# A hybrid decoder trunk: other issue orders in the norm loops, the gated-FFN epilogue and the norms behind each FFN

### What is the reference?

```python
def rmsnorm(x, g):
    y = x * lax.rsqrt(jnp.mean(x * x, axis=-1, keepdims=True) + 1e-6)
    return y * g

def conv_ffn(h, w_up, dw_w, dw_b, w_down):
    u = causal_dwconv(h @ w_up, dw_w) + dw_b          # 3 taps
    gt, v = jnp.split(u, 2, axis=-1)
    return (jax.nn.silu(gt) * v) @ w_down

for i in range(4):
    ...
    h = rmsnorm(x, norm_pre_mix[i]) * (1.0 + sc_m) + sh_m
    y = mixer(h)         # A: GLU, conv of 31 taps, LayerNorm, silu, matmul; B: pooling; C: gated short conv
    x = x + gt_m * rmsnorm(y, norm_post_mix[i])
    h = rmsnorm(x, norm_pre_ffn[i]) * (1.0 + sc_f) + sh_f
    y = conv_ffn(h, f_up_w[i], f_dw_w[i], f_dw_b[i], f_down_w[i])
    x = x + gt_f * rmsnorm(y, norm_post_ffn[i])
```

### What was edited?

Four places issue the same instructions in another order. In `post_norm`, the multiply by `rstd` (p1) of chunk kc+2 is issued between the residual update (p2) of chunk kc and that of kc+1, where before the two of one chunk stood side by side. `ln_apply` of mixer A does the same with its first multiply (q1) and the two operations behind it (q2). In the up-projection of the FFN, the two halves (gate and value) take turns over the two remaining taps. Behind the FFN, the norms of the three sub-tiles are issued as post 0, post 1, pre 0, post 2, pre 1, pre 2, with buffer sets 0, 1, 0, 1, 0, 1; before it was post 0, pre 0, post 1, pre 1, post 2, pre 2 with sets 0, 1, 0, 1, 0, 1.

```diff
     def post_norm(i, which, n, par):
         rms_stats(ybuf, "y", n, par)
         c0 = n * NT
-        for kc in range(KC):
-            t = ntmp()
-            tt(PN_ENG, tmpf[t][:, 0:NT], ybuf[:, kc, c0:c0 + NT], rstd_t[par][:, :], ALU.mult,
-               [("y", kc, n), ("rstd", par)], [("tmp", t)])
+        tl = {}
+
+        def p1(kc):
+            tl[kc] = ntmp()
+            tt(PN_ENG, tmpf[tl[kc]][:, 0:NT], ybuf[:, kc, c0:c0 + NT], rstd_t[par][:, :], ALU.mult,
+               [("y", kc, n), ("rstd", par)], [("tmp", tl[kc])])
+
+        def p2(kc):
+            t = tl[kc]
             stt(xres[:, kc, c0:c0 + NT], tmpf[t][:, 0:NT], LV(i, which, kc), xres[:, kc, c0:c0 + NT],
                 ALU.mult, ALU.add, [("tmp", t), ("lvec", i, which // 3 * 2 + 1), ("x", kc, n)], [("x", kc, n)])
+        p1(0)
+        p1(1)
+        for kc in range(KC):
+            p2(kc)
+            if kc + 2 < KC:
+                p1(kc + 2)
...
     def ffn(i, vc, after_y):
...
-                    for half, b in ((0, bg_), (1, bv_)):
+                    hb_ = ((0, bg_), (1, bv_))
+                    for half, b in hb_:
                         ch = half * NPAIR + j
                         t = ntmp()
-                        w = lambda k, ch=ch: vecs[:, fdw + k * 44 + ch: fdw + k * 44 + ch + 1]
+                        res.append(t)
                         act(tmpf[t][:, 0:NT], ps[b][:, 2:NT + 2], AF.Identity, [("ps", b), ("vecs",)], [("tmp", t)],
-                            scale=w(2), bias=vecs[:, fdb + ch: fdb + ch + 1])
-                        stt(tmpf[t][:, 0:NT], ps[b][:, 1:NT + 1], w(1), tmpf[t][:, 0:NT], ALU.mult, ALU.add,
-                            [("ps", b), ("vecs",), ("tmp", t)], [("tmp", t)])
-                        stt(tmpf[t][:, 0:NT], ps[b][:, 0:NT], w(0), tmpf[t][:, 0:NT], ALU.mult, ALU.add,
-                            [("ps", b), ("vecs",), ("tmp", t)], [("tmp", t)])
-                        res.append(t)
+                            scale=vecs[:, fdw + 2 * 44 + ch: fdw + 2 * 44 + ch + 1], bias=vecs[:, fdb + ch: fdb + ch + 1])
+                    for tap in (1, 0):
+                        for half, b in hb_:
+                            ch = half * NPAIR + j
+                            t = res[half]
+                            stt(tmpf[t][:, 0:NT], ps[b][:, tap:NT + tap], vecs[:, fdw + tap * 44 + ch: fdw + tap * 44 + ch + 1],
+                                tmpf[t][:, 0:NT], ALU.mult, ALU.add, [("ps", b), ("vecs",), ("tmp", t)], [("tmp", t)])
...
-        for n in range(NSUB):
-            after_y(n)
+        after_y()
...
-            def after_ffn(n, i=i):
-                post_norm(i, 5, n, 0)
-                if i + 1 < cfg.nlayers:
-                    pre_norm_mixer(i + 1, n, 1)
+            def after_ffn(i=i):
+                nxt = i + 1 < cfg.nlayers
+                post_norm(i, 5, 0, 0)
+                post_norm(i, 5, 1, 1)
+                if nxt:
+                    pre_norm_mixer(i + 1, 0, 0)
+                post_norm(i, 5, 2, 1)
+                if nxt:
+                    pre_norm_mixer(i + 1, 1, 0)
+                    pre_norm_mixer(i + 1, 2, 1)
```

More of the change, by code:

```diff
@@ L768, in ln_apply, with q1, q2 @@
             par = n % 2
[L769 to L772, removed]
+            tl = {}
+            def q1(kc):
+                tl[kc] = ntmp()
+                tt("dve", tmpf[tl[kc]][:, 0:NT], u2[:, kc, c0:c0 + NT], rstd_t[par][:, :], ALU.mult,
+                   [("y", kc, n), ("rstd", par)], [("tmp", tl[kc])])
+            def q2(kc):
+                t1 = tl[kc]
                 tt(PN_ENG, tmpf[t1][:, 0:NT], tmpf[t1][:, 0:NT], nmr_t[par][:, :], ALU.add,
@@ L776, in ln_apply @@
                     [("h", kc, n)], scale=V(f"alg{slot}", 1, kc), bias=V(f"alb{slot}", 1, kc))
+            q1(0)
+            q1(1)
+            for kc in range(KC):
+                q2(kc)
+                if kc + 2 < KC:
+                    q1(kc + 2)
         def pw2(n):
```

### What does the profiler show before the change?

How to read it: one execution, slowest core, us unless ns; L and a number is a source line. 1 busy time by engine, 2 the same in 40 slices (tenths; PEclk the granted TensorE clock), 3 DMA queues, 4 the chain that set the end, 5 groups by cost and what they waited for, 6 DMA issues and landing times.

```text
span 5430.1 us, 71202 instructions; the slowest of 8 cores (5422.6 to 5430.1 us)
## 1 busy us (share of the span) xinstructions
PE 3773.8 (69%) x21968; PEld 2201.8 (41%) x21968; DVE 2938.4 (54%) x5676; ACT 1958.1 (36%) x3097; POOL 835.8 (15%) x1141
## 2 busy tenths in 40 slices
PE   3983895168946788593893956951694879496697
PEld 2541452035523454252462533530352435253354
DVE  2345555653555535545664446656765566544666
ACT  2124442133333333215543134531452355213552
POOL 1100331022300222000230001310230023000131
PEclk8996897579968898796996977975896989697798
DMA  6430542035412453010342101420242224110142
GB/s 153 109 90 16 134 93 38 0 83 126 98 30 41 113 116 64 8 28 12 49 72 74 22 14 32 69 41 0 33 68 37 44 42 68 32 22 14 28 69 61
DMA packets 93857, 304.72 MB, mean 56 GB/s; under 512 B 11012, under 2 KB 11140, under 8 KB 93488
## 3 DMA queue, kind: packets, MB, share of 16 engines
q0 software_dynamic: 87696, 281.58, 27.5%
q1 hardware_dynamic: 5792, 18.59, 1.0%
HBM read 472.62 MB, written 8.39 MB: 89 GB/s over the span
## 4 chain that ended last, share of the span: by engine, by line
PE 59%; DVE 22%; ACT 11%; issue 5%; DMA 2%; DVEq 0%; POOL 0%; ACTq 0%; POOLq 0%; SPq 0%
PE ps L320 59%; DVE tmpf L326 8%; ACT sqb L496 4%; DVE xres L329 4%; DVE rstd L503 4%; DVE tmpf L329 3%; ACT hb L323 2%; ACT tmpf L323 2%; ACT sd L323 1%; DMA arena<-xin 1%; DMA mslot<-modw 1%; ACT modrow L338 1%; DVE rstd L761 1%; ACT L323 1%; DVEq L162 0%
## 5 line engine op out<-in xcount | busy, mean ns | idle before, releaser
L320 PE MATMUL ps<-hb,wslot 128*128 128x372 bf16 (+2 forms) x11904 | 2065.2, 333 | 17.6 <-ACT hb L323 6.6
L329 DVE SCALAR_TENSOR_TENSOR tmpf<-ps,vecs_sb,tmpf 128x370 f32<-128x370 f32 x2112 | 1232.4, 601 | 744.2 <-ACT tmpf L323 602.9
L320 PEld LDWEIGHTS ps<-hb,wslot 128*128 128x128 bf16 x11904 | 1167.7, 100 | 855.9 <-issue 186.0
L320 PE MATMUL ps<-sqb,onesm 128*128 128x370 bf16 x960 | 286.1, 473 | 1158.9 <-ACT sqb L496 1033.6
L323 ACT ACTIVATE tmpf<-ps,vecs_sb 128x370 f32<-128x370 f32 (+1 forms) x1152 | 713.1, 648 | 572.6 <-PE ps L320 560.3
L326 POOL TENSOR_TENSOR arena<-tmpf 128x370 bf16<-128x370 f32 x528 | 510.7, 967 | 1682.4 <-DVE tmpf L329 834.6
L320 PE MATMUL ps<-arena,wslot 128*128 128x370 bf16 x4608 | 741.4, 321 | 22.8 <-POOL arena L326 22.2
L320 PEld LDWEIGHTS ps<-sqb,onesm 128*128 128x128 bf16 x960 | 118.8, 132 | 1317.1 <-issue 1307.6
L503 DVE RECIPROCAL rstd<-sd 128x370 f32<-128x370 f32 x96 | 236.8, 2466 | 634.4 <-ACT sd L323 634.4
L320 PEld LDWEIGHTS ps<-arena,wslot 128*128 128x128 bf16 x4608 | 446.0, 97 | 316.0 <-issue 44.7
L320 PE MATMUL ps<-arena 128*128 128x370 bf16 x2976 | 488.4, 323 | 37.5 <-DVE arena L326 37.5
(11 more groups left out here) (66 smaller groups left out, 1900.0 us busy)
## 6 DMA issues: line engine op xcount, KB each, us to landing
mslot<-modw POOLq DMA_DIRECT2D x192, 512.0 KB, 5.4
wslot<-wup POOLq DMA_DIRECT2D x176, 512.0 KB, 5.3
wslot<-wdn POOLq DMA_DIRECT2D x128, 352.0 KB, 4.5
wslot<-aw POOLq DMA_DIRECT2D x32, 512.0 KB, 5.2
wslot<-cwin POOLq DMA_DIRECT2D x32, 384.0 KB, 4.6
arena<-xin SPq DMA_DIRECT2D x16, 512.0 KB, 5.2
wslot<-aw POOLq DMA_DIRECT2D x32, 256.0 KB, 4.1
out<-arena SPq DMA_DIRECT2D x16, 512.0 KB, 2.9
```

What stands on the lines that cost most here:

```text
L320: sch.add("pe", lambda e: e.matmul(out, lhsT=lhsT, rhs=rhs, start=start, stop=stop), reads, writes)
L329: sch.add(eng, lambda e: e.scalar_tensor_tensor(out=out, in0=in0, scalar=scalar, in1=in1, op0=op0, op1=op1), reads, writes)
```

### How long did it take before?

| | before |
|---|---|
| time, median of 2 runs | 5528.9 us (5435.33 and 5622.47) |
| the profiled execution, its own time | 5431.65 us |
| its span, slowest core (core 7) | 5430.1 us |
| spans of all cores | 5422.6 to 5430.1 us |
| mean granted TensorE clock | 0.829 to 0.834 of full speed |
| PE busy | 3773.8 us (69%) |
| DVE busy | 2938.4 us (54%) |
| ACT busy | 1958.1 us (36%) |
| POOL busy | 835.8 us (15%) |
| chain that ended last | PE 59%, DVE 22%, ACT 11%, issue 5%, DMA 2% |

### What was expected?

Behind an FFN the kernel was taken as bound by a serial chain, not an engine. Terms of 120, 60 and 5 us summed to 185 off 5431.65; with some lost at stage ends, 5260 us was predicted, range 5205 to 5350.

### Faster or slower?

Slower: a run takes 1.7% more time than it did.

The changed kernel is slower: the ratio of its runs to those of the kernel before is 1.0172, 95% interval 1.0138 to 1.0207. Its median is 5536.33 us of 11 runs (lowest 5511.05) against 5434.59 us of 10 runs (lowest 5428.98). In some executions of any of these kernels the cores of one die run at a lower granted clock and the time is some per cent longer; the ratios here leave those out, so a median of all runs may lie above what a ratio says.

What follows compares the result with a forecast made beforehand.

Steps and rivals of the forecast that it cites:

- The order of the norms behind an FFN: Behind the FFN, one sub-tile's statistics run while DVE applies another's: 20 us less at each of six boundaries, 120 us.
- The pairs of independent DVE operations: Alternating independent operations brings a post-norm pair from 1.17 to about 1.0 us: 60 us over 48; mixer A's apply 5.
- The forecast for all the norms: Norms behind FFNs, post norms and mixer A's apply together take 185 us off 5431.65.
- The FFN's taps give nothing: In the FFN, PE is busy 161 of 163 us, DVE 89; the gate half only comes out 0.6 us later.
- The way to slower that was named: FFN gate's PSUM bank held longer stalls PE 0.6 us in 528 groups, plus 317 us, 5565 us; slower 0.03.

### Why was the prediction wrong?

The forecast was 5260 us, 3.2% faster; the kernel became 1.7% slower. Point by point:

- **The order of the norms behind an FFN: right.** The step said 20 us less at each of six boundaries, from laying the instructions out by hand with the durations of before. The stretch from the first to the last of the six reciprocals went from 83.7 to 59.6 us on average (502.2 to 357.4 us in sum). Of these 24 us, three post norms with pairs cheaper by 0.2 us explain about 5 (an estimate), and the order the other 19.
- **The pairs of independent DVE operations: right, a little better than said.** A pair went from 1.17 to 0.97 us (forecast 1.0). Outside the FFN's boundaries the time fell by 38 us, which is 1.6 us for each of 24 mixer post norms, with mixer A's LayerNorm among it. The forecast for all the norms was 185 us; they gained 189 us on core 0, and with the FFN's taps put back and all else of the change kept the kernel took 5237.9 us, 191.5 us less than the 5429.4 of the kernel before beside it.
- **"The FFN's taps give nothing": wrong, and this decided the sign.** With only the taps taking turns the kernel took 5701 us, ratio 1.052 (1.045 to 1.059). The main cause of the slowdown is the order of the gate half's last tap. It went from the second to the third place on DVE; silu waits for it, and the next group's first-tap operations stand behind silu in ACT's program. So the round DVE, silu, first tap, DVE grew from 1.46 + 0.42 + 0.75 = 2.63 us a group to 1.81 + 0.42 + 0.75 = 2.98 (medians of the phases without modulation), where TensorE needs 2.52, in a loop that runs 528 times. The 16 up phases grew by 273 us. When silu was issued one group later, with the taps left taking turns, TensorE was busy 79.60 of 79.60 us in a phase and the kernel took 5070 us: it is the place of silu in ACT's program that turns the new tap order into a loss.
- **The reading that failed.** The step rested on one window of 163 us in which PE was busy 161 and DVE 89, and concluded that DVE had slack. Only 83.6 us of that window are an up phase; the rest are down-projections, in which DVE has little to do. In the up phase alone DVE was busy 74.2 of 83.6 us, and silu came every 2.57 to 2.62 us against TensorE's 2.52, so the round through ACT had no slack at all. And slack of DVE was the wrong question: the new order made DVE less busy (70.2 us in the phase), and what grew was the round of handovers, which no busy share shows.
- **The way to slower that was named had the right place and size, and the wrong mechanism.** It said that the gate's PSUM bank is held 0.6 us longer in each of 528 groups, plus 317 us, and was given 3 in 100. The loss was 273 us, but banks and taps in that same order cost nothing once silu was out of the way; that the two sizes are near each other is luck. The price was 0.38 us a group in the ten phases without modulation (12.1 us over 32 groups) and 0.79 us in the six with it (25.4 us a phase).
- **What was not seen at all: the modulation in pass 1.** There PE itself waits for ACT to copy a row of the modulation, and that copy stood behind silu, before and after. In one phase this wait went from 28.2 to 48.3 us (about 1.6 and 2.7 us each time), and the granted TensorE clock from 0.84 to 0.80. With the modulation's step issued ahead of silu and the rest of the change kept, each wait was 0.8 us, the clock 0.97, the phase went from 178.2 to 120.7 us and the kernel to 5245 us, ratio 0.969 against the kernel before (0.960 to 0.978). Half of those 57.5 us is idle time of TensorE (28.4), half is that the same matmuls took 29.1 us less at the higher clock. Whether the clock would have stayed up with the waits as they were was not tested.

### What carries over to other kernels?

Before reordering one engine's queue, follow each result to the engine that waits for it, and look at what stands behind that waiter in its own in-order queue: the length of the round decides, and an engine's busy share can fall while the kernel slows. Make independent work alternate only where the end of the chain is off such a round, or move the waiting instruction (here silu) behind the next group's feeding instructions first; with that done on top of the whole change, the kernel went from 1.7% slower than before to 6.7% faster, of which 3.5 points come from the norms. What silu issued later gives with the old order of the taps was not run. Read slack from a window that holds one phase only: a window over two phases averaged a DVE at 89% down to 55%.

### What did the runs show of the hardware?

A DVE operation of 128x370 f32 that waits for the operation just before it starts 0.65 us after it where that one has two operands (kernel before, multiply and update of the post norm), and 0.70 us after it where it is a multiply-add with a third operand (first and second tap of a half). One that does not depend on it starts 0.46 and 0.51 to 0.52 us after it. So a wait on DVE's own last result costs 0.19 us. The Trainium skill, page "VectorE: DVE Perf Modes", section "The DRAIN you can't avoid", states that semaphores after each of a chain of copies cost nothing extra; for the operations of this kernel the measurement differs, 1.17 us a pair with the wait on the operation just before and 0.97 us with an independent one in between, and the measurement decides.

TensorE's clock and its waits went together: in the same phase of pass 1 the granted clock was 0.80 of full speed where PE stood idle 41.0 of 178.2 us, 0.84 at 25.7 of 151.0 and 0.97 at 12.6 of 120.7, with nothing changed between the first and the last but the place of the modulation's step among the instructions; it was 1.00 in the phases of pass 2 even when PE stood idle 0.3 us in every group. The two levels behind these means are 1.2 and 2.4 GHz. The Trainium skill, page "TensorE: Matmul & The Clock Gate", section "What's actually happening", puts it that activity releases a throttle that is on by default; the trace agrees, with 0.80 in the most starved phase.
